# Expert weights in 256 x 1024 tiles, and token rows fetched by an indirect DMA instead of gathered by matmul

## The edit

A weight tile becomes 256 rows by 1024 columns, so that a partition's run in memory is 4 KB and not 2 KB. Slices of the hidden width are worked two by two: blocks (0, 1), (2, 3), (4, 5) and (6). In the last block gate and up tiles keep the old shape. A block has all its gate tiles, then all its up tiles, then the down tiles of the block before. The product of gate and up is written over the gate's tile, and the two turned slices have a buffer each. The silus of two slices follow each other on ScalarE, the two products on VectorE; both halves of an expert's result are now finished by its last tile.

For the tokens, GpSimd stores the normed rows once to memory (`token_rows`). For each expert two one-hot matmuls of one column give the token number of each slot, VectorE turns it into an index, and an indirect DMA fetches 128 rows of 4 KB to XG. PE turns them in two halves of four transposes, at the same two places in the expert's end as `gather` stood (`gather_turned`). The tokens of the very first expert are still gathered by matmul. The core of the diff:

```diff
+    c[:, C_TOK:C_TOK + 2] = t + P * np.arange(2)
...
+MOE_BLOCKS = ((0, 1), (2, 3), (4, 5), (6,))
+LAST_BLOCK = len(MOE_BLOCKS) - 1
+
+
+def tiles_in(n):
+
+    return 2 * len(MOE_BLOCKS[n])
+
+
 def moe_tiles():
 
     out = []
-    for j in range(NJ):
-        out += [("g", j, 0), ("g", j, 1), ("u", j, 0), ("u", j, 1)]
-        if j:
-            out += [("d", j - 1, 0), ("d", j - 1, 1)]
-    return out + [("d", NJ - 1, 0), ("d", NJ - 1, 1)]
+    for n in range(len(MOE_BLOCKS)):
+        out += [(m, n, r) for m in "gu" for r in range(tiles_in(n))]
+        if n:
+            out += [("d", n - 1, r) for r in range(tiles_in(n - 1))]
+    return out + [("d", LAST_BLOCK, r) for r in range(tiles_in(LAST_BLOCK))]
+
+
+def moe_shape(m, n):
+
+    return (4, 512) if m != "d" and len(MOE_BLOCKS[n]) == 1 else (2, 1024)
...
         def moe_src(e, tile):
-            m, j, c = tile
+            m, n, r = tile
             w = {"g": "moe_wg", "u": "moe_wu", "d": "moe_wd"}[m]
             w = a[w][0].rearrange("e r c -> (e r) c")
+            j, (nk, cols) = MOE_BLOCKS[n][0], moe_shape(m, n)
             if m == "d":
-                src = w[bass.ds(e * FF + FS * j, FS), 512 * c:512 * (c + 1)]
+                src = w[bass.ds(e * FF + FS * j + nk * P * r, nk * P), 0:cols]
             else:
-                src = w[bass.ds(e * D + 512 * c, 512), FS * j:FS * (j + 1)]
+                src = w[bass.ds(e * D + nk * P * r, nk * P), FS * j:FS * j + cols]
             return src.rearrange("(k p) n -> p k n", p=P)
...
+                pool.wait_ge(sem("normed_1f"), 2)
+                pool.dma_start(token_rows.rearrange("(t p) d -> p t d", p=P), XN[:, 2:4, :]).then_inc(sem("rows_stored"), 16)
+                pool.wait_ge(sem("rows_stored"), 16)
+                for e in range(NE):
+                    b, n = moe_at(0, e, "ID")
+                    pool.wait_ge(bank_free[b], n + 1)
+                    pool.indirect_dma_start(out=XG, out_offset=None, in_=token_rows,
+                                            in_offset=bass.IndirectOffsetOnAxis(ap=slot_token[:, 0:1], axis=0)).then_inc(sem("rows_gathered"), 16)
...
+                def gather_turned(half, b, n):
+
+                    o, full = bank_ready(b, n)
+                    for k in range(4):
+                        f = 4 * half + k
+                        mm = pe.transpose(o[:, k * P:(k + 1) * P], XG[:, f * P:(f + 1) * P], ident)
+                    mm.then_inc(full, 1)
+
+                def slot_tokens(e):
+                    pe.wait_ge(sem("gather_ready"), e + (p * (NE + 1) + 2))
+                    o, full = bank_ready(*moe_at(p, e, "ID"))
+                    for t in range(2):
+                        mm = pe.matmul(o[:, 0:1], GM[:, t, :], cst[:, C_TOK + t:C_TOK + t + 1], start=t == 0, stop=t == 1)
+                    mm.then_inc(full, 1)
+
...
+                    def gate_or_up(kind, n, r):
+                        w, (nk, cols) = next_tile(), moe_shape(kind, n)
+                        for x, j in enumerate(MOE_BLOCKS[n]):
+                            b, m = moe_at(p, e, kind, j)
+                            if not r:
+                                pe.wait_ge(bank_free[b], m)
+                            for k in range(nk):
+                                f, col = nk * r + k, slice(512 * x, 512 * (x + 1))
+                                if kind == "G" and n == 0 and x == 0 and f % 4 == 0:
+
+                                    pe.wait_ge(sem("tokens_ready"), e * 2 + (2 * p * (NE + 1) + f // 4 + 1))
+                                mm = three(bank[b][:, :], (XTH[:, f, :], XTL[:, f, :]), (w[0][:, k, col], w[1][:, k, col]), f == 0, f == KT - 1)
+                            if r == tiles_in(n) - 1:
+                                mm.then_inc(bank_full[b], 1)
+                        if r < tiles_in(n) - 1:
+                            mm.then_inc(tile_used, 1)
 
...
-                            mm = pe.transpose(o[:, k * P:(k + 1) * P], H[:, k * P:(k + 1) * P], ident)
+                            mm = pe.transpose(o[:, k * P:(k + 1) * P], SIL[:, j % 4, k * P:(k + 1) * P], ident)
...
+                    def down(n):
+                        if n == 0:
+                            for c in range(2):
+                                b, m = moe_at(p, e, "Y", c)
+                                pe.wait_ge(bank_free[b], m)
+                        for r in range(tiles_in(n)):
+                            j, last = MOE_BLOCKS[n][r // 2], n == LAST_BLOCK and r == tiles_in(n) - 1
+                            if r % 2 == 0:
+                                b, m = moe_at(p, e, "HT", j)
+                                pe.wait_ge(bank_free[b], m + 1)
                             w = next_tile()
+                            for c in range(2):
+                                b, _ = moe_at(p, e, "Y", c)
+                                for k in range(2):
+                                    f, col = 2 * (r % 2) + k, slice(512 * c, 512 * (c + 1))
+                                    hidden = slice(f * P, (f + 1) * P)
+                                    mm = three(bank[b][:, :], (TH[:, j % 2, hidden], TL[:, j % 2, hidden]), (w[0][:, k, col], w[1][:, k, col]),
+                                               n == 0 and r == 0 and k == 0, last and k == 1)
+                                if last:
+                                    mm.then_inc(bank_full[b], 1)
+                            if not last:
+                                mm.then_inc(tile_used, 1)
+
+                    for n in range(len(MOE_BLOCKS)):
+                        for r in range(tiles_in(n)):
+                            gate_or_up("G", n, r)
+                            if n == 0 and r % 2:
+                                if r == 1:
+                                    for c in range(2):
+                                        b, m = moe_at(p, e, "Y", c)
+                                        pe.wait_ge(bank_free[b], m)
+                                scatter(r // 2, *moe_at(p, e, "SC", r // 2))
+                        if n:
+                            turn(MOE_BLOCKS[n - 1][0])
+                        for r in range(tiles_in(n)):
+                            gate_or_up("U", n, r)
+                            if n == 0 and r % 2:
+                                scatter(2 + r // 2, *moe_at(p, e, "SC", 2 + r // 2))
+                            if n and r == tiles_in(n) // 2 - 1:
+                                turn(MOE_BLOCKS[n - 1][1])
+                        if n == 2:
+                            slot_tokens(e)
+                        if n == LAST_BLOCK:
+                            if not p:
+                                pe.wait_ge(sem("rows_gathered"), e * 16 + 16)
+                            (gather if p else gather_turned)(0, *moe_at(p, e, "GA", 0))
+                        if n:
+                            down(n - 1)
...
-                    gather(1, *moe_at(p, e, "GA", 1))
-                    down(NJ - 1)
+                    (gather if p else gather_turned)(1, *moe_at(p, e, "GA", 1))
+                    down(LAST_BLOCK)
...
+                    for i, (m, n, r) in enumerate(tiles):
+                        last = r == tiles_in(n) - 1
+                        if m == "g" and last:
+                            for j in MOE_BLOCKS[n]:
+                                b, k = moe_at(p, e, "G", j)
+                                act.wait_ge(bank_full[b], k + 1)
+                                act.activation(SIL[:, j % 4, :], bank[b][:, :], ACT.Silu).then_inc(bank_free[b], 1)
+                            if n:
+                                turned(MOE_BLOCKS[n - 1][0])
+                        if m == "u" and n and r == tiles_in(n) // 2 - 1:
+                            turned(MOE_BLOCKS[n - 1][1])
...
+                    for i, (m, n, r) in enumerate(tiles):
+                        last = r == tiles_in(n) - 1
+                        if m == "g" and n == 0 and r % 2:
+                            scattered(r // 2, *moe_at(p, e, "SC", r // 2))
+                        if m == "g" and n and last:
+                            turned(MOE_BLOCKS[n - 1][0])
+                            if n == 2:
+                                b, k = moe_at(p, e, "ST")
+                                dve.wait_ge(bank_full[b], k + 1)
+                                one_hot(GM, e + 1, SELM).then_inc(sem("gather_ready"), 1)
+                        if m == "u" and n and r == tiles_in(n) // 2 - 1:
+                            turned(MOE_BLOCKS[n - 1][1])
+                        if m == "u" and last:
+                            for j in MOE_BLOCKS[n]:
+                                b, k = moe_at(p, e, "G", j)
+                                dve.wait_ge(bank_free[b], k + 1)
+                                b, k = moe_at(p, e, "U", j)
+                                dve.wait_ge(bank_full[b], k + 1)
```

(110 more changed lines are left out.)

## The computation

```python
def swiglu(x, wg, wu, wd):
    return (jax.nn.silu(x @ wg) * (x @ wu)) @ wd

def moe_swiglu(x, router, wg, wu, wd):      # x: 1 x 256 x 1024, 8 experts, FF 3584, top 2
    xt = x.reshape(b * t, d)
    logits = (xt @ router).astype(F32)
    top_val, top_idx = lax.top_k(logits, TOP_K)
    top_w = jax.nn.softmax(top_val, axis=-1)
    combine = jnp.einsum('nk,nke->ne', top_w, jax.nn.one_hot(top_idx, N_EXPERTS, dtype=F32)).astype(x.dtype)
    out = jnp.zeros_like(xt)
    for e in range(N_EXPERTS):
        out = out + combine[:, e:e + 1] * swiglu(xt, wg[e], wu[e], wd[e])

# reference(): two layers
x = x + g_a * o_lat                          # mixer (mLSTM, GQA, MLA)
if i % 2 == 0: ffn = swiglu with ffn_wg, ffn_wu, ffn_wd
else:          ffn = moe_swiglu with moe_router, moe_wg, moe_wu, moe_wd
x = x + g_f * ffn(modulate(x, norm_ffn[i], sh_f, sc_f))
```

## The kernel as it stood

| what | value |
|---|---|
| median of three runs | 2202.06 us (2196.41 to 2204.84) |
| the profiled execution, its own time | 2198.14 us |
| its span in the trace | 2196.3 us |
| PE busy | 2106.6 us (96%) |
| VectorE (DVE) busy | 1487.0 us (68%) |
| ScalarE (ACT) busy | 1214.3 us (55%) |
| expert weight loads (wg, wu, wd) | 3 x 112 DMAs of 1024 KB, median 6.4 to 6.8 us to landing |
| main DMA queue, 1400 to 1800 us | 70648 packets, 140.31 MB, 97.8% of 16 engines |
| four fp32 matmul records of one column (L1325), in the chain at 1617.76 us | 0.34 us |

### Profiler output for the unedited kernel

One profiled execution on the slowest core, in us unless ns is written; L12 is line 12 of the kernel. 1 busy time (PEld: TensorE's weight loads), 2 busy tenths in 40 slices (PEclk: granted clock), 3 DMA queues, 4 the chain that ended last, 5 costly groups with the idle time before them and its releaser, 6 DMA issues.

```text
span 2196.3 us, 28515 instructions
## 1 busy us (share of the span) xinstructions
PE 2106.6 (96%) x10473; PEld 1692.5 (77%) x10473; DVE 1487.0 (68%) x1714; ACT 1214.3 (55%) x1282; POOL 37.6 (2%) x89
## 2 busy tenths in 40 slices
PE   6999999899999999999988999999999999999997
PEld 3977567688888887877567888888888888888886
DVE  2466675543433334566667888898888889888887
ACT  3345563432233222344556777777777777777774
POOL 1000000000000000000000000000000000000000
PEclk9999999999999999999998999999999999999999
DMA  7315562222222210314545999999999999999994
GB/s 270 104 58 183 176 217 77 96 96 95 95 95 95 96 47 13 93 60 155 205 154 190 367 330 365 355 349 361 337 364 333 359 344 360 364 324 371 340 368 147
DMA packets 246753, 483.61 MB, mean 220 GB/s; under 512 B 7926, under 2 KB 21036, under 8 KB 246684
## 3 DMA queue, kind: packets, MB, share of 16 engines
q1 hardware_dynamic: 245088, 478.84, 61.9%
q10 hardware_dynamic: 972, 2.33, 0.3%
q0 software_dynamic: 624, 1.56, 0.3%
HBM read 481.64 MB, written 1.05 MB: 220 GB/s over the span
## 4 chain that ended last, share of the span: by engine, by line
PE 85%; DVE 6%; ACT 5%; issue 3%; DMA 1%; SPq 0%; ACTq 0%; DVEq 0%
PE bank L882 24%; PE bank L884 24%; PE bank L883 24%; PE bank L906 2%; PE bank L1106 1%; ACT W1H L641 1%; DVE W1L L646 1%; PE bank L917 1%; PE bank L1123 1%; PE bank L1247 1%; PE bank L1283 1%; PE bank L1088 1%; PE bank L1089 1%; DMA ring<-in_mod_w 1%; PE bank L1085 1%
## 5 line engine op out<-in xcount | busy, mean ns | idle before, releaser
L646 DVE TENSOR_TENSOR W0L<-ring,W0H 128x2048 fp32r<-128x2048 f32 x126 | 288.8, 2292 | 113.8 <-ACT W0H L641 113.8
L646 DVE TENSOR_TENSOR W2L<-ring,W2H 128x2048 fp32r<-128x2048 f32 x126 | 288.5, 2290 | 109.9 <-ACT W2H L641 109.9
L646 DVE TENSOR_TENSOR W1L<-ring,W1H 128x2048 fp32r<-128x2048 f32 x126 | 288.4, 2289 | 91.1 <-ACT W1H L641 91.0
L641 ACT ACTIVATE W2H<-ring 128x2048 fp32r<-128x2048 f32 x126 | 241.6, 1918 | 153.5 <-PE bank L884 147.2
L641 ACT ACTIVATE W1H<-ring 128x2048 fp32r<-128x2048 f32 x126 | 241.8, 1919 | 125.4 <-PE bank L884 125.4
L641 ACT ACTIVATE W0H<-ring 128x2048 fp32r<-128x2048 f32 x126 | 241.9, 1920 | 50.1 <-PE bank L884 50.0
L882 PE MATMUL bank<-W1H,TH 128*128 128x512 f32 x560 | 220.4, 394 | 9.1 <-DVE TL L2277 7.4
L882 PE MATMUL bank<-W2H,TH 128*128 128x512 f32 x560 | 218.5, 390 | 0.0
L884 PE MATMUL bank<-W1H,TL 128*128 128x512 f32 x560 | 218.2, 390 | 0.0
L883 PE MATMUL bank<-W1L,TH 128*128 128x512 f32 x560 | 218.1, 390 | 0.0
L884 PE MATMUL bank<-W2H,TL 128*128 128x512 f32 x560 | 218.0, 389 | 0.0
(11 more groups left out here) (352 smaller groups left out, 3874.4 us busy)
## 6 DMA issues: line engine op xcount, KB each, us to landing
ring<-in_moe_wg SPq DMA_DIRECT2D x112, 1024.0 KB, 6.4
ring<-in_moe_wu SPq DMA_DIRECT2D x112, 1024.0 KB, 6.8
ring<-in_moe_wd SPq DMA_DIRECT2D x112, 1024.0 KB, 6.7
ring<-in_mod_w SPq DMA_DIRECT2D x48, 1024.0 KB, 7.4
ring<-in_ffn_wg SPq DMA_DIRECT2D x14, 1024.0 KB, 5.2
ring<-in_ffn_wu SPq DMA_DIRECT2D x14, 1024.0 KB, 5.1
ring<-in_ffn_wd SPq DMA_DIRECT2D x14, 1024.0 KB, 5.1
ring<-in_w_in SPq DMA_DIRECT2D x16, 768.0 KB, 4.4
```

The lines of the kernel that those rows point to most:

```text
L641: act.activation(hi, raw, ACT.Copy).then_inc(split_hi, 1)
L646: dve.tensor_tensor(lo, raw, hi.bitcast(F32), ALU.subtract).then_inc(split_lo, 1)
```

## Expected

The prediction took PE to bound the experts. From 2202 us it took off 18 (1.37 + 1.3 - 0.34, about 2.3 us an expert over eight) and added 3 for bunching: about 2187 us, range 2174 to 2203.

## Timing with the edit

Faster: a run takes 0.52% less time than it did.

The changed kernel took 2188.01 us (median of six runs, 2183.53 to 2191.12), the kernel before 2200.14 us in six runs beside them: a ratio of 0.9948, 95% interval 0.9935 to 0.9961. It is 12 us faster, and the gain is clear of noise. The profiled executions have spans of 2184.2 and 2196.3 us.

What follows compares the result with a forecast made beforehand.

Steps and rivals of the forecast that it cites:

- PE sets the pace, the loads keep up, and 4 KB runs give nothing by themselves: Experts' weight loads: PE busy 123.83 of 125.0 us, load queue waiting for VectorE to free slots; 4 KB runs give nothing.
- The first half gains 1.37 us: First half of the next tokens' gather: 1.8 us becomes 0.43, all 1.37 us gained, as weight tiles are ready behind it.
- The second half shrinks from 2.9 us to 1.6: PE's stretch from the last turn to its next weight matmul: 2.9 to about 1.6 us, about 1.3 gained an expert.
- The token numbers cost 0.34 us: PE's added work for the token numbers of the fetched rows: 0.34 us an expert.
- Bunched work on ScalarE and VectorE costs 0.4 us: Two silus and a turned slice in a row, both result halves at the expert's end: 0.4 us an expert, 3 us.
- The strongest way to the other side: PE waits about a microsecond at each block's gate, up, down: 3.5 us an expert, near 2212 us; slower had chance 0.13.
- The indirect DMA is not waited for: Fetch of the next expert's token rows: it has eight tiles, some 21 us, to land and should cause no wait.

## Afterwards

### Why the prediction was right in its time and off in two of its steps

The forecast was 2187 us and the measured time is 2188.01. **The main cause of the 12 us is that PE's gather of the next expert's tokens shrank from two times 16 matmul records to two times four transposes; of the two halves only the first paid directly.** It fell from 1.70 us to 0.35 in each of eight experts, 10.8 us, less 3.6 us for the token numbers. The rest, about 5 us, came from the order of the new tiles, in which VectorE starts its split sooner at an expert's end (0.57 us before the last turn, and not 0.29 us after it). In the old order the fetch by itself cost time (2201.7 us against 2198.8), as a longer wait of PE was followed by a fall of its clock. Point by point:

- *PE sets the pace, the loads keep up, and 4 KB runs give nothing by themselves.* Right. With the loads cut into 2 KB runs again, and all else as changed, an expert took 123.90 us against 123.89, at a DMA share of 99.6%. A full DMA share was not a bound here, as the load queue of the changed kernel waited for ring slots for 320 of 400 us, and with the 2 KB runs still for 243.
- *The first half gains 1.37 us.* Right in size, 1.35, with some luck: the forecast took 1.8 us for the gather and 0.43 for four transposes, and from start to start they are 1.70 and 0.35, so two small errors cancel.
- *The second half shrinks from 2.9 us to 1.6, as VectorE has caught up.* This term was mis-sized: it became 2.01 us, a gain of 0.87 and not 1.3. VectorE had caught up (it was idle for 0.68 us before its last split), but that does not make it free at the turn. PE leaves a pair of weight buffers at each tile's end, and the split of the next weight into it takes 1.92 us on ScalarE and then 2.29 on VectorE. So at the next tile's end, 2.7 us on, VectorE is still inside it: in the trace the last turn starts at 1541.05, that split took 2.29 us from 1540.48, ScalarE had the turned slice ready at 1542.29, and the slice's low part could start only at 1542.69. Without these 0.40 us the stretch would be 1.6 us (an estimate from these times), which is what was forecast. Moving the last turn one tile ahead took the 2.01 us down to 0.36 and the kernel to 2177.9 us.
- *And that gain belongs to the tiles, not to the transposes.* With the matmul gather put back in the new order the stretch took 2.01 us all the same, so it was right that the tiles bring this gain. With the transposes in the old order it took 2.84. There PE was idle for 2.24 us, and its clock then fell to the lower level for about eight matmuls, 1.6 us an expert, which the forecast had nowhere. That kernel took 2201.7 us, more than the kernel before (2198.8); with six useless matmuls on PE in the same wait it took 2191.7 (2198.2 before).
- *The token numbers cost 0.34 us.* 0.45, with the first weight matmul behind them late by 0.09.
- *Bunched work on ScalarE and VectorE costs 0.4 us.* It did, in one place: a weight tile 0.39 us late after the first half, and 0.43 with the matmul gather, so it stems from the order. The prediction missed that a wait of 0.40 us behind a scatter of the old order would vanish, which paid for it.
- *The strongest way to the other side: PE waits at gate, up and down of each of four blocks.* It did not come: a weight tile is late in one place an expert, by 0.39 us. Its price doesn't add up as it stands either, since about a microsecond at each of twelve places would be some 12 us an expert and not 3.5.
- *The indirect DMA is not waited for.* Right: issued 20 us ahead, it landed after 9.5 us in the median.

By steps the forecast was 1.9 us an expert and 15 us in all; 1.58 and 12 us were measured. That the time came within 1 us of the forecast is luck: the gain was put about 3 us too high, and the start, a median of 2202, about 2 us above the 2200 of six runs.

The two parts don't add. By time over the kernel before, the tiles alone had a ratio of 0.9990 and the fetch alone 1.0015, both together 0.9948. In an expert's time it is -0.40, +0.79 and -1.58 us, and the missing 1.97 us are found: 1.6 of them in the clock that falls only in the old order, most of the rest in waits of the new order that are shorter with the fetch (0.24 us in the last down tile, absent with it).

### What to carry to other kernels

Work taken off the bounding engine counts only up to the next thing that engine waits for: cost each place where it is taken by the time when the other engines deliver, and ask what they will be in the middle of at that moment, not whether they have caught up on average. Where, as here, two engines prepare weights into three pairs of buffers, the second one may still be inside a split at a tile's end, so a short dependent step is better issued one tile before its result is needed (1.08 us an expert in this kernel). And when a wait on TensorE grows, read the granted clock of the stretch behind it: here a wait of 2.24 us cost 1.6 us more in slow matmuls.

### What the runs showed of the hardware

- PE idle for 2.24 us between transposes and matmuls was followed, in all eight experts, by seven or eight matmuls of 512 columns 0.43 us apart (granted clock 0.57 over 3.9 us), which began 0.6 to 1.5 us after PE had resumed; idle for 1.42, 0.92 and 0.91 us at the same place in three other kernels, it was followed by the full clock every time.
- At the full clock these matmuls of rounded operands start 0.227 us apart. The Trainium skill, "TensorE: Matmul & The Clock Gate", section "Wait — 56ns, not 53.3ns?", gives 215.7 ns for 512 columns at the full clock; the trace does not agree, and the measured distance decides.
- A gather by fp32 one-hot matmuls, 16 records of 128 columns, took 1.70 us; four transposes of the same size took 0.35 to 0.44 us. An indirect DMA of 128 rows of 4 KB, beside loads of 360 GB/s, landed 9.5 us after its issue.
